# mLSTM states and rotary work beside the own projections, in place of a stage of their own

**Trace summary.** The page is one execution under the profiler, slowest core; times in us unless marked ns, Lnnn a source line. Parts: engine busy times, 40 slices in busy tenths (PEclk is TensorE's granted clock), DMA queues, the critical chain, the costliest instruction groups (busy, mean ns, idle before and its releaser), DMA issues. The chain is left out here.

```text
span 926.7 us, 15051 instructions; the slowest of 8 cores (913.3 to 926.7 us)
## 1 busy us (share of the span) xinstructions
PE 860.7 (93%) x6318; PEld 791.0 (85%) x6318; DVE 537.5 (58%) x724; ACT 367.6 (40%) x528; POOL 63.5 (7%) x95
## 2 busy tenths in 40 slices
PE   3988999999999999999999899999867999989698
PEld 2888999999999999999998788889765777767487
DVE  3756865567555765568541664310455987988541
ACT  3533423434334434334221533521412674586420
POOL 1200000000000000000000000000050211010000
PEclk8999999999999999999999889999896999999889
DMA  6332334332541325423351523450687921310431
GB/s 196 127 114 70 110 118 146 96 110 91 150 146 69 112 95 171 119 95 92 115 148 48 158 65 116 134 181 1 193 267 187 250 77 52 88 62 2 146 118 54
DMA packets 67645, 108.59 MB, mean 117 GB/s; under 512 B 10165, under 2 KB 50234, under 8 KB 64634
## 3 DMA queue, kind: packets, MB, share of 16 engines
q1 hardware_dynamic: 67578, 107.63, 37.6%
HBM read 71.64 MB, written 32.57 MB: 112 GB/s over the span
## 5 line engine op out<-in xcount | busy, mean ns | idle before, releaser
L429 PE MATMUL a_chan_ps<-a_h_hi,a_wc_hi 128*128 128x256 f32 x640 | 186.9, 292 | 7.4 <-DVE a_h_lo L170 7.3
L430 PE MATMUL a_chan_ps<-a_h_lo,a_wc_hi 128*128 128x256 f32 x640 | 182.4, 285 | 0.0
L431 PE MATMUL a_chan_ps<-a_h_hi,a_wc_lo 128*128 128x256 f32 x640 | 182.4, 285 | 0.0
L443 PE MATMUL a_tok_ps<-a_wt_hi,a_h_hi 128*128 128x264 f32 (+1 forms) x512 | 158.7, 310 | 2.0 <-ACT a_tok L398 1.6
L445 PE MATMUL a_tok_ps<-a_wt_hi,a_h_lo 128*128 128x264 f32 (+1 forms) x512 | 158.2, 309 | 0.0
L444 PE MATMUL a_tok_ps<-a_wt_lo,a_h_hi 128*128 128x264 f32 (+1 forms) x512 | 158.1, 309 | 0.0
L429 PEld LDWEIGHTS a_chan_ps<-a_h_hi,a_wc_hi 128*128 128x128 f32 x640 | 124.0, 194 | 8.5 <-issue 7.7
L430 PEld LDWEIGHTS a_chan_ps<-a_h_lo,a_wc_hi 128*128 128x128 f32 x640 | 124.1, 194 | 0.4
L431 PEld LDWEIGHTS a_chan_ps<-a_h_hi,a_wc_lo 128*128 128x128 f32 x640 | 124.1, 194 | 0.0
L443 PEld LDWEIGHTS a_tok_ps<-a_wt_hi,a_h_hi 128*128 128x128 f32 x512 | 96.3, 188 | 2.8 <-ACT a_tok L398 1.8
L444 PEld LDWEIGHTS a_tok_ps<-a_wt_lo,a_h_hi 128*128 128x128 f32 x512 | 96.4, 188 | 0.0
(11 more groups left out here) (244 smaller groups left out, 1410.8 us busy)
## 6 DMA issues: line engine op xcount, KB each, us to landing
a_xt<-in_x_view SPq DMA_DIRECT2D x15, 1024.0 KB, 5.3
b_w_raw<-in_w_own SPq DMA_DIRECT2D x20, 512.0 KB, 3.9
i_k_space<-ks SPq DMA_DIRECT2D x32, 256.0 KB, 4.3
tok<-a_tok SPq DMA_DIRECT2D x16, 388.0 KB, 4.3
km<-a_km_tok SPq DMA_DIRECT2D x16, 384.0 KB, 4.6
r_v<-tok SPq DMA_DIRECT2D x3, 1552.0 KB, 16.4
r_km<-km SPq DMA_DIRECT2D x3, 1536.0 KB, 11.3
ks<-a_ks_hi SPq DMA_DIRECT2D x16, 256.0 KB, 2.5
```

The costliest lines, as they stand in the source:

```text
L429: nc.tensor.matmul(out, wc_hi[:, i, k, :], hi[:, k, :], start=(k == 0), stop=False)
L430: nc.tensor.matmul(out, wc_hi[:, i, k, :], lo[:, k, :], start=False, stop=False)
L431: mm = nc.tensor.matmul(out, wc_lo[:, i, k, :], hi[:, k, :], start=False, stop=(k == KC - 1))
L443: nc.tensor.matmul(out, hi[:, k, t], wt_hi[half][:, k, :], start=(k == 0), stop=False)
```

**Starting point.**

- time, median of 3 runs: 927.16 us (926.95 to 927.45)
- profiled execution: 928.45 us
- span of its slowest core (core 3): 926.7 us
- spans of the cores: 913.3 to 926.7 us
- TensorE busy: 860.7 us (93% of the span)
- VectorE busy: 537.5 us (58%)
- ScalarE busy: 367.6 us (40%)
- GpSimd busy: 63.5 us (7%)

**Reference program.**

```python
h = _rmsnorm(x, norm_g)
proj = h @ w_in
(qa, ka, va, za, qm, km, vm, im, fm, om, zm, qs, ks, vs, zs) = jnp.split(proj, idx, axis=-1)
q_a = _rope(_rmsnorm(_heads(qa, SWA_HEADS), q_norm_g))
k_a = _rope(_rmsnorm(_heads(ka, SWA_KV_HEADS), k_norm_g))
y_a = _merge(_swa_attention(q_a, k_a, v_a, sinks)) * jax.nn.silu(za)
qk_m = jax.nn.silu(_causal_dwconv(jnp.concatenate([qm, km], axis=-1), conv_w, conv_b))
h_m = _mlstm(_heads(q_m, MLSTM_HEADS), _heads(k_m, MLSTM_HEADS), _heads(vm, MLSTM_HEADS), i_pre, f_pre)
y_b = _merge(h_m) * jax.nn.sigmoid(om) * jax.nn.silu(zm)
y_c = _merge(_stick_breaking(_heads(qs, SB_HEADS), _heads(ks, SB_HEADS), _heads(vs, SB_HEADS))) * jax.nn.silu(zs)
return x + jnp.concatenate([y_a, y_b, y_c], axis=-1) @ w_out
```

**Patch.** The stage r_ and its class of segments are gone. The own projections run in the order: two QS blocks, three QM blocks, ten token units, then ZA, ZM, ZS and OM. Behind a unit u TensorE does one piece of the former stage: the rows of decays are spread behind units 14 to 17, eight half segments of 3 or 4 tiles are multiplied behind units 19 to 26, and the rotary results are turned behind units 24 to 28 (the last). Keys of a half are weighed by VectorE (segment 1 was weighed by GpSimd before). The stage takes over VectorE's and ScalarE's work of the old one, waits at its start for some stores of the stage ahead of it, and loads only the first block of stick-breaking keys ahead. Core of the diff:

```diff
-    items = []
-    for i, blk in enumerate(blocks):
-        items.append(blk)
-        if i >= 5 and i % 2 and (i - 5) // 2 < QKV // P:
-            items.append((TOKEN, (i - 5) // 2))
+    EARLY = 5
+    tokens = [(TOKEN, m) for m in range(QKV // P)]
+    items = blocks[0:EARLY] + tokens + blocks[EARLY:]
     block_at = [items.index(blk) for blk in blocks]
     last_token = items.index((TOKEN, QKV // P - 1))
-    units = []
-    for i, (kind, m) in enumerate(blocks):
-        units += [(kind, m, i, half) for half in ((0, 1) if kind == QM else (0,))]
-    CH_UNITS = len(units)
-
-    units += [(TOKEN, "q", j, 0) for j in range(OWN)] + [(TOKEN, "kv", j, 0) for j in range(OWN)] + [(TOKEN, "halo", p, 0) for p in range(OWN // 2)]
+    channel_units = lambda part: [(kind, m, blocks.index((kind, m)), half) for kind, m in part for half in ((0, 1) if kind == QM else (0,))]
+    token_units = [(TOKEN, "q", j, 0) for j in range(OWN)] + [(TOKEN, "kv", j, 0) for j in range(OWN)] + [(TOKEN, "halo", p, 0) for p in range(OWN // 2)]
+    units = channel_units(blocks[0:EARLY]) + token_units + channel_units(blocks[EARLY:])
+    TOKENS_DONE = len(channel_units(blocks[0:EARLY])) + len(token_units)
     BANKS, RING = 4, 2
     QLEAD = 4
-    CONV_AFTER = (4, 5, 7)
+    CONV_AFTER = (7, 8, 9)
...
-        GATE_PE = {2: gates.turn, 6: gates.turn_last, 9: gates.spread, 11: gates.turn_back}
-        GATE_ACT = {2: gates.soften, 11: gates.columns}
-        GATE_DVE = {3: gates.clip, 4: gates.sums, 5: gates.states, 8: gates.weights, 13: gates.scale}
+        GATE_PE = {2: gates.turn, 6: gates.turn_last, 10: gates.spread, 12: gates.turn_back}
+        GATE_ACT = {2: gates.soften, 12: gates.columns}
+        GATE_DVE = {3: gates.clip, 4: gates.sums, 9: gates.states, 10: gates.weights, 11: gates.scale}
+        SPREAD = {14 + j: j for j in range(OWN)}
+        HALF = {19 + k: k for k in range(HALF_SEGS)}
+        TURN = {24 + t: t for t in range(1 + OWN)}
...
+        def stored_early(engine):
+
+            for b in range(2):
+                engine.wait_ge(stored["ks"][b], 16 * GROUPS)
+            engine.wait_ge(stored["tok"][0], 16 * GROUPS)
+            engine.wait_ge(stored["steps"][0], 16 * (STEP_GROUPS // 2))
+
...
+                def load_half(k):
+                    tiles, b = half_tiles(k), k % 2
+                    if k >= 2:
+                        sp.wait_ge(half_done, k - 1)
+                    sp.dma_start(km[b][:, 0:len(tiles), :], A["km"][:, tiles.start:tiles.stop, :]).then_inc(half_in[b], 16)
+                    sp.dma_start(v1[b][:, 0:len(tiles), :], A["tok"][:, tiles.start:tiles.stop, :]).then_inc(half_in[b], 16)
+                stored_early(sp)
                 for i in range(1, len(items)):
...
+                    if i == 12:
+                        sp.wait_ge(kept, TOKENS_DONE)
+                        load_half(0)
+                        for dst, src in ((gain, "qk_norm_g"), (eps, "eps"), (rope, "rope")):
+                            sp.dma_start(dst[:], A[src]).then_inc(rope_in, 16)
+                        load_half(1)
+                        sp.dma_start(own["v_prev"][CHUNK:P, :, :], own["v_own"][0:CHUNK, :, :]).then_inc(moved, 16)
+                        for s in range(2):
+                            sp.dma_start(own["v_prev"][0:CHUNK, s::2, :], va_halo[s * CHUNK:(s + 1) * CHUNK, :, :]).then_inc(moved, 16)
+                    if 13 <= i < 13 + HALF_SEGS - 2:
+                        load_half(i - 11)
+                    if i == 14:
+                        sp.wait_ge(silu_done, 1)
+                        sp.dma_start(A["mq"].rearrange("(m p) t -> p m t", p=P), conv[:].rearrange("p m s t -> p m (s t)")).then_inc(mq_out, 16)
+                inputs.load_first(sp)
...
+                    if u in SPREAD:
+                        j = SPREAD[u]
+                        act.wait_ge(arg_spread, j + 1)
+                        for h in range(H):
+                            ins = nc.scalar.activation(heads.arg[j][:, h, :], arg_ps[:, h, :], ACT.Exp, scale=-1.0, bias=cols[:, j * SEG + SEG - 1, h:h + 1])
+                        ins.then_inc(decayed, 1)
+                        act.wait_ge(wq_spread, j + 1)
+                        nc.scalar.activation(heads.wq[j], wq_ps, ACT.Copy).then_inc(wq_kept, 1)
+                    if u == TOKENS_DONE - 1:
+                        act.wait_ge(kept, TOKENS_DONE)
+                        nc.scalar.activation(rot, qk[:], ACT.Square).then_inc(squared, 1)
+                        act.wait_ge(rope_in, 48)
+                        act.wait_ge(summed, 1)
+                        nc.scalar.activation(rstd[:], ss[:], ACT.Ln, scale=1.0 / HEAD, bias=eps[:]).then_inc(rooted, 1)
+                        act.wait_ge(rooted, 1)
+                        nc.scalar.activation(rstd[:], rstd[:], ACT.Exp, scale=-0.5).then_inc(rooted, 1)
+                    if u in TURN:
+                        t = TURN[u]
+                        act.wait_ge(turned, t + 1)
+                        if t == 0:
+                            act.wait_ge(moved, 16 * 3)
+                            nc.scalar.activation(k_t[:, :, 0:CHUNK], turn_ps[:, 0:2, :].rearrange("p m (s t) -> p (m s) t", t=CHUNK), ACT.Copy).then_inc(turn_kept, 1)
+                        else:
+                            nc.scalar.activation(q_t[:, t - 1], turn_ps[:, 0:3, :], ACT.Copy)
+                            nc.scalar.activation(k_t[:, t - 1, CHUNK:], turn_ps[:, 3, :], ACT.Copy).then_inc(turn_kept, 1)
...
+                def multiply_half(k):
+
+                    g, b, tiles = k // 2, k % 2, half_tiles(k)
+                    if k == 0:
+                        pe.wait_ge(wq_kept, OWN)
+                    if g >= 2 and k % 2 == 0:
+                        pe.wait_ge(state_done, g - 1)
+                    for h in range(H):
+                        pe.wait_ge(half_weighed, k * H + h + 1)
+                        for c in range(len(tiles)):
+                            mm = nc.tensor.matmul(dc(g)[:, h, :], km[b][:, c, h * D:(h + 1) * D], v1[b][:, c, h * E:(h + 1) * E],
+                                                  start=(k % 2 == 0 and h == 0 and c == 0), stop=True, skip_group_check=True)
+                    mm.then_inc(half_done, 1)
+
+                def turn_roped(t):
+                    if t == 0:
+                        pe.wait_ge(rope_step, 4)
+                    else:
+                        pe.wait_ge(turn_kept, t)
+                    first, count = (OWN * 8, 2) if t == 0 else ((t - 1) * 8, 4)
+                    for m in range(count):
+                        mm = nc.tensor.transpose(turn_ps[:, m, :], qk[:, first + 2 * m:first + 2 * m + 2, :].rearrange("p h d -> p (h d)"), ident[:])
+                    mm.then_inc(turned, 1)
                 for u, (kind, m, i, half) in enumerate(units):
                     if u in GATE_PE:
                         GATE_PE[u](pe)
@@ -691,6 +827,12 @@
                         for n, (stationary, moving) in enumerate(parts):
                             mm = nc.tensor.matmul(out, stationary, moving, start=(k == 0 and n == 0), stop=(k == KC - 1 and n == 2))
                     mm.then_inc(done, 1)
+                    if u in SPREAD:
+                        spread_rows(SPREAD[u])
+                    if u in HALF:
+                        multiply_half(HALF[u])
+                    if u in TURN:
+                        turn_roped(TURN[u])
...
+                def normalise():
+                    dve.wait_ge(squared, 1)
+                    nc.vector.tensor_reduce(ss[:], rot, AX.X, ALU.add).then_inc(summed, 1)
+                    dve.wait_ge(rooted, 2)
+                    nc.vector.tensor_tensor(qk[:], qk[:], rstd[:].unsqueeze(2).to_broadcast([P, N_QK, HEAD]), ALU.mult).then_inc(rope_step, 1)
+
+                def apply_gain():
+                    dve.wait_ge(rope_in, 48)
+                    dve.wait_ge(rope_step, 1)
+                    for x, g in ((part(qk, PARTS[0])[:, :, 0:SWA_HEADS, :], 0), (part(qk, PARTS[0])[:, :, SWA_HEADS:, :], 1), (part(qk, PARTS[1]), 1)):
+                        _, j, h, _ = x.shape
+                        nc.vector.tensor_tensor(x, x, gain[:, g:g + 1, :].unsqueeze(2).to_broadcast([P, j, h, HEAD]), ALU.mult).then_inc(scaled, 1)
+
+                def turn_angles():
+                    dve.wait_ge(rotated, 4)
+                    for at in PARTS:
+                        nc.vector.tensor_tensor(part(qk, at), part(qk, at), angles(at, 0, HEAD), ALU.mult).then_inc(rope_step, 1)
+                    dve.wait_ge(rope_step, 3)
+                    nc.vector.tensor_tensor(qk[:], qk[:], rot, ALU.add).then_inc(rope_step, 1)
+
+                def weigh_half(k):
+                    b, tiles = k % 2, half_tiles(k)
+                    dve.wait_ge(half_in[b], 32 * (k // 2 + 1))
+                    for h in range(H):
+                        keys = km[b][:, 0:len(tiles), h * D:(h + 1) * D]
```

(151 more changed lines are left out.)

219 lines of the change are left out of this document (37 added, 182 removed).

**Outcome.** The kernel now needs 0.7% more time.

The changed kernel takes 933.95 us (median of 4 runs, 932.05 to 935.4) against 927.31 us before: a ratio of 1.007, 95% interval 1.005 to 1.0091, so it is slower by 6.6 us. Timed again beside the last of its experiments it took 934.37 us, ratio 1.0065 (1.0022 to 1.0107). The profiled execution took 934.76 us; its slowest core (core 4) spans 932.9 us, and TensorE is busy 864.6 us of that, against 860.7 us of 926.7 us before. In some executions of any kernel here the cores of one die run some per cent longer at a lower clock; the ratios leave these out, and so does the median of the kernel in which GpSimd waits.

What follows compares the result with a forecast made beforehand. TensorE was taken to bound the kernel around the change, except inside the removed stage. 927.2 - 16.5 (joining) + 5 (token weights) + 6 (first half of keys) + 1 (old stores) = 922.7 us; predicted 922.5, range 913 to 932 us.

Steps and rivals of the forecast that it cites:

- What can be had from joining the stages: Between last own projection and next stage's first score product: of 55.5 us, at best 16.5 us go.
- TensorE's own work: The removed stage's 40.76 us of TensorE work, moved behind the projection blocks, adds about 35.5 us at full clock.
- 3.5 us of tail: Behind the new last block: its transposes, their copies and a stage switch still take some 3.5 us.
- Wait for the token weights: Right after the queries, token products need all five token weights; TensorE waits for the last, costing 5 us.
- The walk through the queues: Token weights' loads, splits and convolutions followed in order: last weights ready at about 558, TensorE at about 553.
- Wait for the first half of keys: First half of keys is weighed behind the whole normalisation, so TensorE must wait, costing 6 us.
- The chain: From last token unit: square, reduce, root, multiply, next weights, gain, weighing; about 20 us against 13 us of TensorE work.
- Waits at the start of the stage: At the stage's start, waiting for the old stores costs perhaps 1 us.
- The strongest way to the other side: Token-weight and first-half waits are 10 us each, 1.6 MB loads delaying weights, clock falling behind each: about 932 us.

Runs made afterwards that it cites:

- the last of its experiments: Changed kernel with first half of keys weighed earlier, convolutions behind weight blocks 9, 10 and 11, GpSimd held until the second half is weighed: 919.02 us, ratio 0.9898.

**Why the prediction was wrong.**

It forecast 922.5 us, with 913 to 932 us as range, faster with a chance of 0.64. The kernel took 933.95 us and was slower by 6.6 us.

**Main cause of the outcome.** TensorE waits for the first half of keys. In the new order VectorE weighs it only after the whole normalisation of the rotary queries, and beside GpSimd; TensorE waited 9.1, 1.2 and 1.2 us for it, and the granted clock was 0.70 to 0.71 (mean) through the wait and the 13 us behind it. With this weighing alone moved to a gap in which VectorE was idle, the kernel took 925.6 us, 8.4 us less than the changed kernel (5.7 us by the ratios to the kernel before), and so the loss was gone. The second cause is the order of convolutions and token weights: with the convolutions moved alone, the kernel took 930.14 us.

**What can be had from joining the stages (forecast 16.5 us).** The forecast took the 55.5 us between the last projection and the first score, less TensorE's own work there, less 3.5 us of tail. Its direction holds: with the weighing and the convolutions reordered and GpSimd held back, the kernel took 919.02 us, some 9 us below the kernel before, and TensorE still waited 4.0 and 0.7 us for weights and 2.4 us for keys. 16.5 us less these waits is 9.4 us; that they are all of the rest is argued, not shown.

**TensorE's own work (forecast 35.5 us in place of 40.76, at full clock): a step that failed.** The clock stood in the sum only as a gain of 5.3 us. TensorE was busy 177.9 us in the stretch from the own projections to the attention stage before the change and 177.2 us after it (means over the cores, the same 1,050 products), so only 0.7 us of it came. With the weighing moved alone it was 174.1 us; with the convolutions reordered and GpSimd held back too, it was 173.8 us, 4.1 us less than before. So the gain of the clock comes only when the new waits are gone.

**Wait for the token weights (forecast 5 us).** TensorE's wait was 2.8 us. With the convolutions behind the weights it was gone, and the kernel took 3.8 us less (2.3 us by the ratios). The idle time of the stretch fell by 3.7 us and its busy time not at all (177.2 and 177.7 us), so the price is the wait and no clock beside it. The walk through the queues was right: the last token weights were ready at 557.6 us, forecast about 558; TensorE came to them at 554.9 us, forecast 553.

**Wait for the first half of keys (forecast 6 us): the step that failed most.** The chain was put at 20 us from the last token unit and TensorE's own work at 13 us, a wait of 7 that was written down as 6. TensorE's own work took 13.6 us, as forecast. The chain took 22.6 us to the first head and 28.1 us to the last, TensorE waited 11.5 us there, and moving the weighing alone saved 8.4 us. Two things had been left out of the chain.

- The weighing was priced at 3.16 us, from a trace row of 7 tiles where GpSimd was idle. For its 3 tiles it took 6.09 us, because GpSimd's rotary products are released by the same gain. With GpSimd made to wait, it took 1.56 us and the kernel 927.63 us. The trace of the kernel before already showed the price beside GpSimd, 6.23 us for one segment of 8 tiles while GpSimd worked against 3.56 us for the next one:

```profile
679.13 7.61 POOL L1560 TENSOR_TENSOR r_rot<-k_qk,r_rope 128x1024 f32<-128x1024 f32 x4
681.33 6.23 DVE L1611 TENSOR_TENSOR r_km<-r_km,k_cols 128x768 f32<-128x768 f32 x4 [13.31 <-DMA r_v<-tok]
...
695.99 3.56 DVE L1611 TENSOR_TENSOR r_km<-r_km,k_cols 128x768 f32<-128x768 f32 x4 [2.40 <-DMA r_v<-tok]
```

- The root of the normalisation waits for one semaphore of three loads, and the largest, the angles that it does not use, is queued behind 1.2 MB of keys and values: 2.70 us. The kernel before waited for the same load, 4.01 us:

```profile
661.57 0.33 ACT L1529 ACTIVATE r_rstd<-r_ss,r_eps 128x36 f32<-128x36 f32 x1 [4.01 <-DMA r_rope<-in_rope]
```

The old stage also named the table set by hand ahead of time and had one table load, at 654.13 us; the new code leaves it out, so that one load stands before the logarithm, one before the exponential, 1.28 us each. By the Trainium skill ("ScalarE: Activation LUTs", Table sets: the hidden batching unit) one named set holds both functions; the one load of the kernel before agrees, and in the changed kernel, where no set is named, there are two, at 611.98 and 616.30 us. Neither delay was tried alone.

The two steps together are the miss: by the forecast the idle time of the stretch would have changed by less than 1 us (14.7 us of the old gap gone but for 3.5, and 12 us of new waits) and the busy time by -5.3 us. Measured were +5.2 and -0.7 us, 9 us more in all (the forecast is from one core, the measurement a mean over eight).

**Waits at the start of the stage (forecast 1 us).** TensorE's first wait was 5.7 us, 5.5 us before: nothing.

**What the prediction did not mention.** The attention stage needs its second key block with its second unit. The change loads it only at that stage's start, and TensorE waited 5.1 us in the changed kernel. In the kernel before, this part alone changed nothing (926.6 us, ratio 1.0, 0.999 to 1.0011). The attention stage is 1.3 us longer in the changed kernel (mean over the cores), and what that consists of is open.

**The strongest way to the other side** was named as both waits being longer and the clock falling behind them, at 932 us. That is close to what happened at the first half of keys, but the reason given for it, 1.6 MB loads holding up the weights, was not it: the weights that TensorE waited for instead once the half was early cost 3.1 us, and reordering, with GpSimd held back, brought the kernel to 919.02 us with the same loads.

**What to carry to other kernels.**

When a stage is folded into a busy one, TensorE takes its instructions in a fixed order, so each folded piece needs a look at what stands ahead of its input on VectorE and ScalarE at that point; the piece with the shortest needs (here a weighing of 1.56 us) goes ahead of the long chain that it does not depend on. Price a VectorE instruction from a row with the same neighbours on GpSimd. Count on a higher clock for moved work only where no new wait stands near it: the long wait here cost 6.1 us of idle time and 3.1 us in the busy time of the same products, the short one for the token weights only its length. A change that loses may hold the gain still: the same fold with the weighing and the convolutions reordered and GpSimd held back went from 0.7% slower to 1.0% faster.

**What the runs showed that was not expected.**

- Four multiplies of VectorE took 6.09 us beside GpSimd's products and 1.56 us without them, four times as long. But with GpSimd started between two weighings, the next four, of 4 tiles, took 1.96 us although GpSimd was at work, and GpSimd's four products took 8.26 us instead of 6.16.
- Making GpSimd wait until the first half was weighed shortened the mean stretch by 4.6 us: 2.7 us of waits, and 1.9 us in the busy time of the same products.
- A wait of 5.64 us for a transfer at the start of the attention stage left the kernel's time as it was (926.6 against 927.05 us).
